# Loading the expert weights of a mixture-of-experts step in 2 MB pieces throughout, and using the early-loaded slot first in the last step

**Profile.** The page is one execution under the profiler, slowest core; times in us unless marked ns, Lnnn a source line. Parts: engine busy times, 40 slices in busy tenths (PEclk is TensorE's granted clock), DMA queues, the critical chain, the costliest instruction groups (busy, mean ns, idle before and its releaser), DMA issues.

```text
span 1077.4 us, 14353 instructions
## 1 busy us (share of the span) xinstructions
PE 1048.3 (97%) x5848; PEld 492.2 (46%) x5848; DVE 271.9 (25%) x755; ACT 166.2 (15%) x298; POOL 18.1 (2%) x26
## 2 busy tenths in 40 slices
PE   8999999999999999999999999999999999999997
PEld 6873544444444444444454444443434334334466
DVE  6673611111111111111111111111111111111143
ACT  2631411111111110011111110111111011001134
POOL 0200200000000000000000000000000000000001
PEclk9999999999999999999999999999999999999999
DMA  9976799999999999999999999999999999999931
GB/s 305 381 284 265 297 426 429 426 434 430 431 428 428 424 430 431 431 430 433 431 428 429 428 430 426 431 428 431 431 431 428 435 426 434 428 423 427 423 130 40
DMA packets 28685, 427.26 MB, mean 397 GB/s; under 512 B 4480, under 2 KB 5504, under 8 KB 10200
## 3 DMA queue, kind: packets, MB, share of 16 engines
q1 hardware_dynamic: 28632, 426.45, 93.9%
HBM read 424.61 MB, written 1.43 MB: 395 GB/s over the span
## 4 chain that ended last, share of the span: by engine, by line
PE 79%; DMA 19%; SPq 1%; DVE 1%; ACT 0%; issue 0%; ACTq 0%
PE bank L1590 32%; PE bank L1626 18%; DMA ring<-in_w 18%; PE bank L1497 5%; PE bank L1259 4%; PE bank L1478 3%; PE bank L1704 3%; PE bank L1338 3%; PE bank L1524 2%; PE bank L1606 2%; PE bank L1489 2%; DMA w_in<-in_w_in 1%; PE bank L1613 1%; PE bank L1568 1%; PE bank L1424 1%; SPq L351 1%
## 5 line engine op out<-in xcount | busy, mean ns | idle before, releaser
L1590 PE MATMUL bank<-ring,xgT 128*64 128x512 f32 x2040 | 447.2, 594 | 15.1 <-DMA ring<-in_w 14.9
L1590 PEld LDWEIGHTS bank<-ring,xgT 128*64 128x64 f32 x2040 | 146.6, 137 | 296.9 <-issue 267.3
L1626 PE MATMUL bank<-ring,actT 128*64 128x512 f32 x1024 | 233.6, 598 | 0.4 <-ACT actT L692 0.4
L1140 DVE TENSOR_SCALAR wpick<-slot_no,pos,share 128x128 f32<-128x128 f32 (+1 forms) x96 | 27.1, 339 | 380.9 <-PE bank L1590 380.9
L1626 PEld LDWEIGHTS bank<-ring,actT 128*64 128x64 f32 x1024 | 68.0, 136 | 115.0 <-issue 110.6
L690 ACT ACTIVATE sig<-gmin 128x512 f32<-128x512 f32 x32 | 20.2, 630 | 441.2 <-DVE gmin L1146 441.2
L1078 DVE TENSOR_TENSOR xgT<-bank,vecT 128x512 f32<-128x512 f32 x32 | 22.1, 692 | 208.7 <-PE bank L1489 208.0
L1497 PE MATMUL bank<-wpickT,y 64*128 64x256 f32 x528 | 66.2, 389 | 0.5 <-ACT y L706 0.5
L1497 PEld LDWEIGHTS bank<-wpickT,y 64*128 64x128 f32 x528 | 48.2, 186 | 31.7 <-issue 26.0
L703 ACT ACTIVATE y<-bank 128x512 f32<-128x512 f32 x31 | 18.5, 597 | 227.3 <-PE bank L1626 227.3
L1146 DVE TENSOR_SCALAR gmin<-bank 128x512 f32<-128x512 f32 x32 | 22.1, 692 | 106.5 <-PE bank L1590 106.5
(11 more groups left out here) (287 smaller groups left out, 612.4 us busy)
## 6 DMA issues: line engine op xcount, KB each, us to landing
ring<-in_w SPq DMA_DIRECT2D x53, 4096.0 KB, 35.0
ring<-in_w SPq DMA_DIRECT2D x85, 2048.0 KB, 31.2
w_in<-in_w_in SPq DMA_DIRECT2D x3, 2048.0 KB, 14.8
w_out<-in_w_out SPq DMA_DIRECT2D x1, 4096.0 KB, 24.3
w_pg<-in_w_pg SPq DMA_DIRECT2D x4, 1024.0 KB, 23.7
w_in<-in_w_in SPq DMA_DIRECT2D x3, 512.0 KB, 8.0
h<-in_x_prompt SPq DMA_DIRECT2D x1, 1024.0 KB, 10.0
w_pp<-in_w_pp SPq DMA_DIRECT2D x1, 1024.0 KB, 8.1
```

The costliest lines, as they stand in the source:

```text
L1140: ins = dve.tensor_scalar(wpick[0:rows, t, :], slot_no[0:rows, :], pos[0:rows, t, bass.ds(i, 1)], share[0:rows, t, bass.ds(i, 1)], ALU.is_ ...
L1590: ins = pe.matmul(bank[part][r, :], xgT[:, (k % FOUR) * W1_QUADS + k // FOUR, :], w[:, c:c + HALF], start=False, stop=(k == W1_SLOTS - 1), ...
L1626: ins = pe.matmul(bank[2][CAP * m:CAP * (m + 1), :], actT[:, half:half + CAP], pair[:, c:c + HALF], start=(f == 0), stop=(f == FF // P - 1 ...
```

**Starting point.**

| what | value |
|---|---|
| time, median of three runs | 1077.85 us |
| profiled execution, its time | 1079.1 us |
| profiled execution, its span | 1077.4 us |
| PE busy | 1048.3 us (97%) |
| DVE, ACT busy | 271.9 us, 166.2 us |
| share of the chain that ended last | PE 79%, DMA 19% |
| granted TensorE clock, mean | 0.997 |
| bytes moved by DMA | 427.26 MB, mean 397 GB/s |

**Task.**

```python
def moe(x, w_r, b_r, w1, b1, w2, b2):
    ...
    for e in range(N_EXPERTS):                      # 32 experts
        hdn = xt @ w1[e] + b1[e]                    # w1[e]: 1024 x 2048, f32, 8 MB
        gate = jnp.minimum(hdn[:, :D_FF_EXPERT], SWIGLU_LIMIT)
        up = jnp.clip(hdn[:, D_FF_EXPERT:], -SWIGLU_LIMIT, SWIGLU_LIMIT)
        act = (up + 1.0) * gate * jax.nn.sigmoid(SWIGLU_ALPHA * gate)
        out = out + combine[:, e:e + 1] * (act @ w2[e] + b2[e])   # w2[e]: 1024 x 1024, 4 MB
```

**Change tried.** Every weight transfer of the ring becomes a half, 2 MB. `load_half` replaces `load_quad`; `refill` always issues two transfers, each as soon as two slots are free, where one of 4 MB waited for four. `whole_in` and the rules on which quads come whole go away, and `filled` waits for the half alone. So the 53 transfers of 4 MB become 106 of 2 MB. The transfers of steps 0 to 2, 30 and 31 and all of W2 stay as they are. In step 31 the order of the W1 slots becomes 7, 0, 1, ... 6: the slot in `ahead` is multiplied first. Matmuls, bytes and buffers stay the same.

```diff
-        whole_in = [sem(f"whole_in{s}") for s in range(AREAS)]
         half_in = [[sem(f"half_in{s}{c}") for c in "ab"] for s in range(AREAS)]
...
-            def load_quad(r, j, e, part=None, without_ahead=False):
+            def load_half(r, j, e, part, without_ahead=False):
 
                 s = (QUADS * r + j) % AREAS
+                cols = slice(2 * part * FF2, (2 * part + (1 if without_ahead else 2)) * FF2)
                 if j < W1_QUADS:
                     src = a["w1"][0][bass.ds(e, 1)][:, FOUR * j * P:FOUR * (j + 1) * P, :].rearrange(
-                        "e (p q) n -> p (e q n)", q=FOUR)
-                    dst = area[s]
-                    if part is not None:
-                        cols = slice(2 * part * FF2, (2 * part + (1 if without_ahead else 2)) * FF2)
-                        dst, src = dst[:, cols], src[:, cols]
+                        "e (p q) n -> p (e q n)", q=FOUR)[:, cols]
                 else:
...
-                sp.dma_start(dst, src).then_inc(whole_in[s] if part is None else half_in[s][part], 16)
+                sp.dma_start(area[s][:, cols], src).then_inc(half_in[s][part], 16)
...
-            def refill(earlier, more, r, j, parts, last=False):
+            def refill(earlier, more, r, j, last=False):
...
-                if parts == 1:
-                    sp.wait_ge(slots_free, earlier * (PERIOD * SLOTS) + (FOUR * g + FOUR))
-                    load_quad(r, j, e)
-                else:
-                    for part in range(2):
-                        sp.wait_ge(slots_free, earlier * (PERIOD * SLOTS) + (FOUR * g + 2 * part + 2))
-                        load_quad(r, j, e, part, last and (j, part) == (W1_QUADS - 1, 1))
+                for part in range(2):
+                    sp.wait_ge(slots_free, earlier * (PERIOD * SLOTS) + (FOUR * g + 2 * part + 2))
+                    load_half(r, j, e, part, last and (j, part) == (W1_QUADS - 1, 1))
...
                 def filled(j, part):
...
-                    if halves:
-                        pe.wait_ge(half_in[s][part], (half + 1) * 16)
-                    else:
-                        pe.wait_ge(whole_in[s], (whole + 1) * 16)
+                    pe.wait_ge(half_in[s][part], period * (FILLS * 16) + (g // AREAS + 1) * 16)
                     return area[s][:, 2 * part * FF2:2 * (part + 1) * FF2]
...
-                for k in range(W1_SLOTS):
+                order = list(range(W1_SLOTS))
+                if tail and phase == LAST - 1:
+                    order = order[-1:] + order[:-1]
+                for k in order:
...
                     if tail and phase == LAST - 1 and k == W1_SLOTS - 1:
                         pe.wait_ge(ahead_in, 16)
                         w = ahead
+                    else:
+                        if k % 2 == 0:
+                            pair = filled(k // FOUR, (k % FOUR) // 2)
+                        w = pair[:, (k % 2) * FF2:(k % 2 + 1) * FF2]
...
-                                            start=False, stop=(k == W1_SLOTS - 1), skip_group_check=True)
-                        if part == 0 and k == W1_SLOTS - 1:
+                                            start=False, stop=(k == order[-1]), skip_group_check=True)
+                        if part == 0 and k == order[-1]:
                             ins.then_inc(gate_made, 1)
```

More of the change, by code:

```diff
@@ L54, in decode_step @@
     LAST = NE % PERIOD
-    HALVES_AT_FIRST = (0, 1, 3, 4, 6, 7, 10)
     def blocks_of(r):
@@ L331, in decode_step @@
         POOL_SUMS = 5 + KD - 2
[L333 to L343, removed]
+        FILLS = PERIOD * QUADS // AREAS
         block = ctx.enter_context(nc.Block())
@@ L414, in load_quad @@
                         "e (p q) n -> p (e q n)", q=FOUR)
-                    dst = area[s][:, 2 * part * FF2:2 * (part + 1) * FF2]
-                sp.dma_start(dst, src).then_inc(whole_in[s] if part is None else half_in[s][part], 16)
+                sp.dma_start(area[s][:, cols], src).then_inc(half_in[s][part], 16)
             for g in range(3):
                 sp.wait_ge(z_made, NB * (g + 1))
-                load_quad(0, g // 2, 0, g % 2)
+                load_half(0, g // 2, 0, g % 2)
             sp.wait_ge(vt_ready, NT)
@@ L425, in _ @@
             sp.wait_ge(z_made, 4 * NB)
-            load_quad(0, 1, 0, 1)
+            load_half(0, 1, 0, 1)
             sp.wait_ge(news_ready, 1)
@@ L432, in _ @@
             for part in range(2):
-                load_quad(0, 2, 0, part)
+                load_half(0, 2, 0, part)
             sp.wait_ge(wout_late, 1)
-            load_quad(1, 0, 1, 1)
+            load_half(1, 0, 1, 1)
             sp.wait_ge(mixed_made, NT)
-            load_quad(1, 0, 1, 0)
-            load_quad(1, 1, 1, 0)
+            load_half(1, 0, 1, 0)
+            load_half(1, 1, 1, 0)
             sp.wait_ge(b1_placed, 16 * 4 * PARTS)
@@ L442, in _ @@
             sp.wait_ge(xs_h, 3)
-            load_quad(1, 1, 1, 1)
+            load_half(1, 1, 1, 1)
             sp.wait_ge(steps_ready, 1)
@@ L446, in _ @@
             load_ahead((blocks * PERIOD + (NE + PERIOD + LAST - 1)) % NE)
-            def refill(earlier, more, r, j, parts, last=False):
+            def refill(earlier, more, r, j, last=False):
                 s, g = (QUADS * r + j) % AREAS, QUADS * (PERIOD * more + r) + j - AREAS
                 e = (earlier * PERIOD + (PERIOD * more + r)) % NE
-                if parts == 1:
-                    sp.wait_ge(slots_free, earlier * (PERIOD * SLOTS) + (FOUR * g + FOUR))
-                    load_quad(r, j, e)
-                else:
-                    for part in range(2):
-                        sp.wait_ge(slots_free, earlier * (PERIOD * SLOTS) + (FOUR * g + 2 * part + 2))
-                        load_quad(r, j, e, part, last and (j, part) == (W1_QUADS - 1, 1))
+                for part in range(2):
+                    sp.wait_ge(slots_free, earlier * (PERIOD * SLOTS) + (FOUR * g + 2 * part + 2))
+                    load_half(r, j, e, part, last and (j, part) == (W1_QUADS - 1, 1))
             for r in range(1, PERIOD):
                 for j in range(2 if r == 1 else 0, QUADS):
-                    refill(0, 0, r, j, 2 if in_halves(QUADS * r + j) else 1)
+                    refill(0, 0, r, j)
             with sp.Fori(0, blocks) as i:
@@ L466, in _ @@
                     for j in range(QUADS):
-                        refill(i, 1, r, j, 1 if j < W1_QUADS else 2)
+                        refill(i, 1, r, j)
             for r in range(LAST):
                 for j in range(QUADS):
-                    refill(blocks, 1, r, j, 2, r == LAST - 1)
+                    refill(blocks, 1, r, j, r == LAST - 1)
             sp.wait_ge(slots_free, blocks * (PERIOD * SLOTS) + (PERIOD + LAST - 1) * SLOTS)
@@ L1542, in filled @@
                     s, g = (QUADS * phase + j) % AREAS, QUADS * phase + j
-                    if type(period) is int:
-                        g += ONE * period
-                        whole, half, halves = fills(g, False), fills(g, True), in_halves(g)
-                    else:
[L1547 to L1551, removed]
-                    if halves:
-                        pe.wait_ge(half_in[s][part], (half + 1) * 16)
-                    else:
-                        pe.wait_ge(whole_in[s], (whole + 1) * 16)
+                    pe.wait_ge(half_in[s][part], period * (FILLS * 16) + (g // AREAS + 1) * 16)
                     return area[s][:, 2 * part * FF2:2 * (part + 1) * FF2]
@@ L1575, in step @@
                         turn_first_wpick()
[L1576 to L1582, removed]
                     if tail and phase == LAST - 1 and k == W1_SLOTS - 1:
```

**Estimate beforehand.** The never-pausing weight stream was taken to bound the kernel: 3.2 us for 53 splits less 1.55 us slack gives +1.65, from 1077.85 to 1079.5 us, range 1076.3 to 1080.9.

**Outcome.** New time over old: 1.0019, so close to no change.

The changed kernel takes 1080.32 us, the median of 15 runs (1079.53 to 1081.02), beside 1078.09 us (1077.47 to 1079.16, 15 runs) for the kernel before: a ratio of 1.0019, with a 95% interval of 1.0012 to 1.0026. It is slower by some 2 us (2.23 between the medians), on the border of 0.2% or 2.16 us that I had set for no change: the ratio lies just inside it, its interval on both sides, and the median itself is above the 1080.0 that I had named as slower. The forecast was 1079.5, +1.65.

What follows compares the result with a forecast made beforehand.

Steps and rivals of the forecast that it cites:

- The stream binds, and the end is a largest of sums: Weight stream never pauses, 29.25 us a step against PE's 27.56; the end is the largest landing plus PE work behind it.
- Slack 1.55 at step 30's last half: Second half of step 30's second W1 quad lands 1.55 us before PE wants it, capping the gain.
- The price of 53 splits: Each 4 MB transfer split in two costs 0.06 us, lengthening the stream by 3.2 us (2.1 to 4.8) by step 30.
- The finer waits: PE starts step 29's second W1 quad on its first half; the binding wait goes, the end comes 1.55 us earlier.
- The order of the last step, 0.35: In step 31, the slot in `ahead` first raises the second quad's first-half slack from 1.2 to 2.9, worth 0.35 us.
- SP costs nothing: 53 more issues of 0.33 us on SP's queue, about 18 us in all, cost no time while transfers queue 24.5 to 41.3.
- w_pg in reserve: Last w_pg transfer lands 2.8 us before the gate needs it, so it does not bind: 3.2 - 2.8 = +0.4.
- Free halves: Rival: splits cost the stream nothing, so the end comes 1.55 us earlier, 1076.3 us; chance 0.20.
- Latency paid: Rival: each of 53 added transfers pays 2.6 us latency in turn, +136 us, 1214 us; chance 0.02.
- One late landing more: Rival: the new transfer pattern meets another 0.7 us stream loss before step 30, +2.35, 1080.2 us; chance 0.18.
- the chance of 0.32 for slower: Chance of over 1080.0 us: late landing 0.16, latency 0.02, forecast cases with a split over 0.07 us 0.14.

Runs made afterwards that it cites:

- finer only at the end: Kernel before with the last step's new order, 10 loop W1 quads in halves, step 30's last W1 half as two separately awaited 1 MB transfers: 1076.98 us, ratio 0.9988.
- the order alone: Kernel before with only the new slot order in the last step, all transfers as before: 1077.96 us beside 1077.98, ratio 1.0002.
- halves alone: Changed kernel with the old slot order in the last step: 1080.33 us, ratio 1.0020 of the kernel before.
- one quad: Kernel before with the last step's new order and only every fifth step's second W1 quad in halves, 5 splits: 1077.10 us, ratio 0.9991.
- pieces of 1 MB: Changed kernel with each W1 half of steps 0 to 29 issued as two transfers that PE awaits together: 1088.93 us, ratio 1.0101 of before.

**Why the prediction was right, point by point.**

- **The stream binds, and the end is a largest of sums: right.** DMA share 1.01 in mid-stream, and the experiments' last landings are at pieces that the slacks named: step 29's quad, step 30's last half, the last step's half (with a late landing's help in the run that is finer only at the end).
- **Slack 1.55 at step 30's last half: right.** It is the chain's last landing after the change, and -1.2 + 3.9 - 1.55 gives the difference of the spans to 0.05. From that landing to the end of the span it is 85.8 us after the change and 87.4 before (1077.4 - 990.0), 1.5 less.
- **The price of 53 splits: too small, 3.2 where the streams show 3.4 to 3.9.** It is the one term that was mis-sized, and it makes most of the difference between +1.65 and the measured +2.23. Two clean steps of the stream took 58.49 before and 58.74 after, 0.06 a split, the value that I took; but one landing in that stretch of before is late, and by the medians of all landings its transfers make 58.44. By the same medians a split costs 2 x 4.893 - 9.717 = 0.07, 3.7 in all. From the first landing to step 30's last half the stream took 850.6 and 851.0 in the two traces without a split (before, the order alone) and 854.5 and 854.4 in the two with 53 (after, halves alone). The kernel with one quad puts 3.2 on 48 splits, 0.067. All lie within the 2.1 to 4.8 of the prediction; a figure with two digits was drawn from rows good to 0.1.
- **The finer waits gain at one place, up to 1.55: right,** by the chain of the run with one quad; its time, -0.9 with 5 splits that cost 0.3, agrees, at the edge of what can be told.
- **The order of the last step, 0.35:** right by the chains of three runs, and in size by the traces of halves alone and of the changed kernel (0.36). The times don't resolve it.
- **SP costs nothing: right in time, wrong in the row.** 0.33 us an issue holds only while the queue has room (below).
- **w_pg in reserve: right.** Its last transfer lands at 1011.3 + 28.3 = 1039.6; the gate (line 1671) starts at 1038.51 and needs it about 2.2 later.

```profile
L338 SPq DMA_DIRECT2D w_pg<-in_w_pg x4: 393/463/7038, 1009.8 to 1011.3; - x4
...
DMA to landing us min/median/max: 22.1/25.3/28.3
```

```profile
1038.51 1.82 PE L1671 MATMUL bank<-tail_nT,w_pg 128*128 128x264 f32 x7
```

- **The rivals.** Free halves: fallen, by the pieces of 1 MB. Latency paid: fallen by the same run, 8.6 us and not 100 (the section of the Trainium skill that the prediction sets beside this rival is on DMAs issued from GpSimd; SP issues these). One late landing more: the median lies nearer to this rival's 1080.2 than to the forecast, but not by its mechanism. There are late landings, further behind the one ahead than their size takes elsewhere (59.97 - 58.74 = 1.2 after, 59.22 - 58.49 = 0.7 before), and from the first landing to step 30's last half all of them together cost about as much in both traces, some 7.8 us before and 8.0 after. In the traces with at most 53 splits the sum is 7.6 to 8.5, whatever the kernel; its division into five or more landings differs even between two traces with the same transfers. Their cause wasn't tried and stays open. The border of 0.2% was near enough that 0.3 us of price decides between no change and slower; the chance of 0.32 for slower was no misplaced caution.

**What to carry to other kernels.**

Where a queue never pauses, as here, its order and length fix every landing, and a smaller piece buys only an earlier start at the one place that binds last; list the slack of each late piece, split those with the least, and leave all others as large as they come. A split is not free in such a stream even if the queue is full and its latency hidden: count the rows that it adds, not the transfers (here 0.07 us for 128 of them). Of two profiled executions compare stretches, not spans: here 1.2 of 2.3 us was hidden by where the stream happened to start.

**What the runs showed of the hardware that I had not expected.**

An issue on SP's queue takes 0.33 us, but longer when much is outstanding. In the changed kernel the longest of its issues took 1.77 us and a transfer took up to 46.5 us to land; in the kernel with pieces of 1 MB (line 412) the median issue took 1.93 us and the longest 8.2 (durations in ns, min/median/max):

```profile
L399 SPq DMA_DIRECT2D ring<-in_w x192: 327/333/1772, 41.9 to 987.9; - x192
...
DMA to landing us min/median/max: 7.2/35.1/46.5
```

```profile
L412 SPq DMA_DIRECT2D ring<-in_w x240: 327/1927/8248, 42.1 to 940.1; - x120
...
DMA to landing us min/median/max: 4.6/29.0/34.1
```

In the changed kernel's trace all seven issues on the ring that took over 1 us began with nine halves outstanding, 18 MB, and a landing fell into each of them. So the queue takes only so much ahead. 1 MB pieces wait 29 us at the median where 2 MB ones wait 35: smaller pieces mean fewer bytes in the queue. It cost nothing that shows here, since the stream still never paused; in a kernel whose SP has something urgent behind such an issue it would have to wait. The w_pg rows above have one of 7.0 us, those of before one of 4.3.
